# One column group of 128 in place of two groups of 64 in the expert passes that have one expert

**Trace summary.** How to read it: one execution, slowest core, us unless ns; L and a number is a source line. 1 busy time by engine, 2 the same in 40 slices (tenths; PEclk the granted TensorE clock), 3 DMA queues, 4 the chain that set the end, 5 groups by cost and what they waited for, 6 DMA issues and landing times. The chain is left out here.

```text
span 2855.7 us, 44970 instructions
## 1 busy us (share of the span) xinstructions
PE 2586.1 (91%) x13801; PEld 1281.4 (45%) x13802; DVE 1084.5 (38%) x3199; ACT 585.4 (20%) x1378; POOL 386.9 (14%) x314
## 2 busy tenths in 40 slices
PE   6999989999899999999996588989997999899995
PEld 3566555645433333333332366666553333333331
DVE  3443351534333333333332743451543233233323
ACT  2222341411111111111111341331310111111111
POOL 0000001000022222222221200001000212112122
PEclk9999999999999999999998799999998999999998
DMA  7120203043688998999993402202346999998983
GB/s 273 58 93 30 113 21 143 4 181 128 228 281 310 344 327 281 325 325 323 335 371 98 172 1 93 89 16 116 115 178 251 351 394 398 396 392 306 382 319 112
DMA packets 104984, 619.35 MB, mean 217 GB/s; under 512 B 22832, under 2 KB 23088, under 8 KB 64688
## 3 DMA queue, kind: packets, MB, share of 16 engines
q1 hardware_dynamic: 69744, 525.06, 46.7%
q0 software_dynamic: 33696, 87.63, 12.7%
q10 hardware_dynamic: 1440, 5.24, 0.5%
HBM read 578.84 MB, written 77.99 MB: 230 GB/s over the span
## 5 line engine op out<-in xcount | busy, mean ns | idle before, releaser
L1575 PE MATMUL ps<-wgu,xT 128*64 128x512 f32 x2048 | 454.9, 597 | 3.1 <-issue 3.1
L1575 PE MATMUL ps<-wgu,SGx 128*64 128x512 f32 x1536 | 351.7, 610 | 22.5 <-DMA wgu<-in_exp_gu 18.3
L1504 POOL DMA_INDIRECT ffn_rows<-Y,six x114 | 182.5, 1601 | 1120.0 <-issue 651.1
L678 PE MATMUL ps<-w_in,wgu 128*128 128x512 f32 (+3 forms) x768 | 267.8, 509 | 15.0 <-PEq L435 3.8
L1575 PEld LDWEIGHTS ps<-wgu,xT 128*64 128x64 f32 x2048 | 141.8, 137 | 261.9 <-issue 260.7
L1584 PE MATMUL ps<-wd,hiddenT 128*64 128x512 f32 x1040 | 239.2, 602 | 5.6 <-issue 5.6
L1575 PEld LDWEIGHTS ps<-wgu,SGx 128*64 128x64 f32 x1536 | 110.6, 140 | 223.4 <-issue 217.0
L678 PEld LDWEIGHTS ps<-w_in,wgu 128*128 128x128 f32 x768 | 149.8, 198 | 124.9 <-issue 111.9
L1584 PE MATMUL ps<-wd,csil 128*64 128x512 f32 x784 | 180.6, 602 | 9.1 <-issue 8.5
L1758 DVE TENSOR_TENSOR hidden<-silu,ps 128x256 f32<-128x256 f32 x64 | 27.0, 421 | 375.8 <-ACT silu L1690 375.8
L1685 ACT ACTIVATE Y<-ps,wc 128x512 f32<-128x512 f32 x114 | 78.3, 687 | 421.6 <-PE ps L1584 421.6
(11 more groups left out here) (496 smaller groups left out, 3077.2 us busy)
## 6 DMA issues: line engine op xcount, KB each, us to landing
wgu<-in_exp_gu SPq DMA_DIRECT2D x128, 2048.0 KB, 30.1
wd<-in_exp_d SPq DMA_DIRECT2D x128, 1024.0 KB, 9.3
wgu<-in_ada_w SPq DMA_DIRECT2D x40, 1024.0 KB, 4.9
ada_start<-in_ada_w SPq DMA_DIRECT2D x8, 1024.0 KB, 8.3
w_in<-in_w_in SPq DMA_DIRECT2D x4, 2048.0 KB, 10.1
w_in<-in_w_out SPq DMA_DIRECT2D x4, 2048.0 KB, 12.5
wgu<-ffn_rows SPq DMA_DIRECT2D x16, 512.0 KB, 8.8
w_in<-in_w_in SPq DMA_DIRECT2D x2, 3072.0 KB, 14.2
```

The costliest lines, as they stand in the source:

```text
L678: last = pe.matmul(pp[i % 2][:, at:at + c1 - c0], held.columns(k, i), wg[g % 2][:, k, c0:c1], start=(k == 0), stop=(k == KD - 1))
L1504: pool.indirect_dma_start(out=v.acc_dram, out_offset=bass.IndirectOffsetOnAxis(ap=six[j][:, 0:1], axis=0), in_=Y[j][:, :], in_offset=None, ...
L1575: last = pe.matmul(ps[h * HB:(h + 1) * HB, 0, :], xT[:, k, h * HB:(h + 1) * HB], wgu[w[h]][:, k, :], start=(k == 0), stop=(k == KD - 1))
```

**Old kernel.**

| what | value |
|---|---|
| median of 3 runs | 2854.56 us (2852.11 to 2857.07) |
| the profiled execution | 2857.52 us, its span 2855.7 us |
| TensorE busy in the span | 2586.1 us, 91% |
| weight loads of TensorE | 1281.4 us, 45% |
| VectorE, ScalarE, GpSimd busy | 38%, 20%, 14% |
| mean granted TensorE clock | 0.961 of full |
| first to last product of the expert passes | layer 0: 758.8 to 1553.0 us; layer 1: 2179.1 to 2822.6 us |

**Task.**

```python
def step(acc, blk):                       # one block of slots of one expert
    tok, w, e = blk
    xb = h_pad[tok]                       # rows of 1024
    y = (jax.nn.silu(xb @ wg[e]) * (xb @ wu[e])) @ wd[e]     # 1024 -> 256, 256 -> 1024
    return acc.at[tok].add(y * w[:, None].astype(y.dtype)), None
```

**Patch.** In a pass whose two halves use the same weight buffer, the two products with 64 stationary columns each become one with 128; passes of two experts keep the two products. This holds for G and for D. Loops, waits, buffers and all other engines stay as they are.

```diff
+                def row_groups(w):
+
+                    if w[0] == w[1]:
+                        return [(slice(0, P), w[0])]
+                    return [(slice(0, HB), w[0]), (slice(HB, P), w[1])]
+
                 def gate_up_products(w, count):
                     wait_weights(w_gu, w, count)
                     for k in range(KD):
-                        for h in range(2):
-                            last = pe.matmul(ps[h * HB:(h + 1) * HB, 0, :], xT[:, k, h * HB:(h + 1) * HB], wgu[w[h]][:, k, :],
-                                             start=(k == 0), stop=(k == KD - 1))
+                        for rows_of, b in row_groups(w):
+                            last = pe.matmul(ps[rows_of, 0, :], xT[:, k, rows_of], wgu[b][:, k, :], start=(k == 0), stop=(k == KD - 1))
                     last.then_inc(gate_up, 1)
 
                 def down_products(w, count):
                     wait_weights(w_d, w, count)
                     for f in range(2):
                         for c in range(2):
-                            for h in range(2):
-                                last = pe.matmul(ps[h * HB:(h + 1) * HB, 1 + c, :], G[:, f, h * HB:(h + 1) * HB],
-                                                 wd[w[h]][:, f, c * 512:(c + 1) * 512], start=(f == 0), stop=(f == 1))
+                            for rows_of, b in row_groups(w):
+                                last = pe.matmul(ps[rows_of, 1 + c, :], G[:, f, rows_of], wd[b][:, f, c * 512:(c + 1) * 512],
+                                                 start=(f == 0), stop=(f == 1))
                     last.then_inc(down, 1)
```

**Outcome.** Faster: a run takes 0.78% less time than it did.

The changed kernel takes 2833.3 us (median of 4, 2831.0 to 2833.8) against 2855.6 us of the kernel before (4 runs): a ratio of 0.9922, interval 0.9905 to 0.9939, 22 us less. A later pair of the same two programs gave 0.9911 (0.9893 to 0.9928). The forecast was 14.8 us less; the time lies at the lower end of the forecast's own range (2833 to 2846).

A forecast was written before the change was run, and what follows sets the result against it. Layer 0 was taken as bound by the tensor engine, layer 1's middle by memory. Gains of 13.2 us in layer 0 after scatter losses and 1.6 in layer 1 made 14.8: median 2840 us, own range 2833 to 2846.

The forecast's parts named there:

- rivals 4 and 5: Merged passes: 128-column loads do not hide, 3025 us, chance 0.02; or half the products take half the time, 2662, 0.01.
- the seams: Between phases of merged passes: no column-width change, so first loads come forward; 0.40 us a pass, chance 0.64.
- T to D: Merged pass, from T to D: 1.02 us now, 0.88 then, a gain of 0.14.
- D to H: Merged pass, from D to H: 3.59 us now, 3.44 then, a gain of 0.15.
- H to L: Merged pass, from H to L: 0.27 us now, 0.22 then, a gain of 0.05.
- G to T: Merged pass, G to T: 7.02 us now; 6.88 plus 0.08 for the first load then; gain 0.06.
- the upper bound of 0.48: Gain in us of a merged pass if G's first load hides under L as well; median 2834.6.
- Rival 1: Seams stay because semaphore waits and loop branches, not width, hold loads back; 2854.6 to 2858 us, chance 0.19.
- what is lost to scatters: Layer 0, about 890 to 947, 1335 to 1400, 1444 to 1500 us: half of nine merged passes' 3.6 us lost.
- Rival 2: Layer 0: seams go, but half the gain is given back to scatters and weight loads; 2847 us, chance 0.09.
- Rival 3: Layer 1: earlier loads lengthen the chain's 21 scatters, up to 13.59 from 11.96 us; 2874 us, chance 0.05.
- theory C: First passes of the layers: code the engine reaches for the first time comes late; less code means less waiting.

The follow-up runs named there:

- the two classes: Kernels sorted by matmuls run in layer 1's second G: 32, first T to fifth 67.0 to 68.0 us; 16 or 18, 58.6 to 59.3 us.
- the long class: Before, before again, only D merged, and merged G cut into halves of 256: 32 matmuls in layer 1's second G, first T to fifth 67.0 to 68.0 us.
- the other eight: Kernels running 16 matmuls in layer 1's second G, or 18 with an added small product: first T to fifth 58.6 to 59.3 us.

**Why the prediction was right, and where it was too small.**

**Right: what bounds, and that the products give nothing.** Mid-stream times are unchanged (0.444 and 0.443), and rivals 4 and 5 have fallen: loads of 128 columns take 0.19 us and hide under matmuls of 0.43. The Trainium skill's sentence in "TensorE: Matmul & The Clock Gate", Part 3, The mechanism, that loads overlap matmuls in flight only when the row group differs, is not what these rows show: all products here are of 128 rows. (The same section, a few lines above, also lets a load go ahead into a background weight buffer; these rows do not speak against that.)

**Right: the seams.** The steps against what was measured, in us (the middle value over layer 0 from the third T on, merged phases):

| step | forecast | before to after |
|---|---|---|
| T to D | 0.14 | 1.03 to 0.87 after a merged G: 0.15 (0.93 after another: 0.10) |
| D to H | 0.15 | 3.59 to 3.44: 0.15 |
| H to L | 0.05 | 0.27 to 0.22: 0.06 |
| L to G | none | 0.22 to 0.15: 0.07 |
| G to T | 0.06 | 7.02 to 6.95: 0.07 |

Together 0.50 (0.49 in the string) where 0.40 was taken. The mis-sized term is G's first load: it was charged with 0.08 in G and credited with nothing ahead of it. It is 0.07 us earlier under L, which is what the upper bound of 0.48 had allowed for. Rival 1 has fallen: the branches and waits are all still there, and width alone brings about half of the lost time back.

**Half right: what is lost to scatters.** By the middle values of its steps the steady part of layer 0, with 36 merged D and 35 merged G, would be some 17.5 us shorter; 13.7 were seen, so some 3.7 were lost, against the 1.8 forecast. Nine scatters wait for scatters as before, 90.0 us in all for 91.2, and the first 63 scatters take 740.5 us for 754.2. The loss stands in steps that are over 0.08 us longer than the middle value of their kind: from G to T 3.9 us for 2.4 before (T waits 3.0 us for gathered rows for 2.1), from T to D 1.5 us in nine passes, and from D to H 0.7 us in seven, where before there were none. All but four of these 21 steps lie between 907 and 948 us or between 1442 and 1473, that is, in two of the three places where the prediction had the scatters set the pace. What these late D wait for stays open. Rival 2, half the gain lost, has fallen.

**Missed: the heads of the layers.** The sum had 1.6 us for layer 1 and the seams' share for the first passes of layer 0. Measured were 5.5 and 6.1. The waits of 3.06, 4.23 and 4.25 us stood in the trace of before, the first two even as issue in the prediction's own, and the prediction did not ask what would become of them. They are less where fewer instructions are run; that is shown for layer 1 by the two classes.

Two kinds of rows bear on what the engine waits for there. The first are transfers of instructions, 16 KB each, on queue 8. In the whole kernel before and after, and then between the first and the fifth T of layer 1 before and after:

```profile
q8 instruction: 69, 1.13, 0.2%
q8 instruction: 64, 1.05, 0.2%
...
q8 instruction: 8, 0.13, 0.7%
q8 instruction: 5, 0.08, 0.7%
```

All four kernels of the long class have 8 at the head of layer 1, and the other eight 5; past the heads, up to the last T of each layer, no kernel has any. The second are the branches among the control instructions. At the head of layer 1 some branches of the tree of leaves take over 3 us: three before (5.37 us from 2189.49, 3.69 from 2200.43, 6.66 from 2213.65), two after (4.30 from 2166.56, 7.12 from 2171.50). Again each kernel of the long class has three and the other eight have two, and past the heads of the layers no branch in any loop takes over 0.6 us. In each of the five a transfer of instructions begins (at 2192.50, 2201.76, 2217.93; 2168.54, 2174.46). The waits of 4.23, 4.25 and, after, 3.16 us stand at such branches; the one of 7.12 us costs no wait, since it lies beside the matmuls of the second G. So the large waits at the heads are branches that take long in the first passes alone, as theory C has it. That such a branch waits for the transfer is inferred from the two standing together, and why 16 more matmuls bring one long branch more stays open.

**Layer 1 gives a part back.** At its fifth T the changed kernel leads by 8.4 us, at its last by 5.5. Its chain of waits goes over to the scatters earlier, at 2187.86 us, behind its third T at 2181.31; before, at 2255.66, behind its sixth at 2248.97:

```profile
2182.35 3.61 PE ps L1589 x16
2186.09 0.76 DVE Y L1757
...
2187.86 13.19 DMA ffn_rows<-Y,six
...
2201.93 12.00 DMA ffn_rows<-Y,six
```

Rival 3, scatters that grow, did not come: the chain of layer 1 now goes through 25 scatters of 10.63 to 13.19 us, 12.04 on average, where 21 of 11.96 were before; that is below the 12.66 of the rival, and layer 1 is shorter.

So of the 26.5 us between the two profiled executions 13.7 are the forecast mechanism in layer 0's steady part, 11.6 lie in the first passes of layer 0 and in layer 1, most of it in waits that the sum did not have, and 1.2 are in work that the change hardly touches. The forecast came out within the range because the unforeseen part had the same sign; that is luck.

**What to carry to other kernels.**

Two column groups of 64 that run side by side cost in mid-stream what one of 128 costs; look at the distance between pairs before counting products. What a narrower group costs is each change of width in the tensor engine's stream, here some 0.1 us at a seam, so phases of one width belong next to each other. Waits that the profile calls issue at the first turns of a loop are part of the sum: ask of each whether the change will run fewer instructions there, and look at the transfers of instructions and at the branches beside it.

**What was not expected of the hardware.**

Sixteen more matmuls with their loads in one single pass, the second G of layer 1, go with 8 to 9 us at the head of the layer, and with three more transfers of instructions and one more long branch there. At the exit of a loop its unused turns alone took 3.3 us. Matmuls of 256 moving columns with a load of 128 each keep the rate of those with 512: 6.99 us against 6.95 for the same products.
